# Latent value products among the rounds of the attention with two maps, outputs in one bank; two smaller reorderings

## The chip, the cores and the metric

The kernel runs on one core of one Trainium2 chip. TensorE (PE, its weight loads PEld) multiplies, VectorE (DVE), ScalarE (ACT) and GpSimd (POOL) do the rest, SyncE (SP) issues most DMAs. The metric is the device time of one execution in microseconds, median of the runs.

## The reference

One encoder layer over 512 prompt rows and 64 rows of a second request, which has 128 cached positions. What matters here:

```
z = rms(x) @ w_in                  # q_lat 384, ckv 256 + rotary key 32, dq, dk, dv, ga, gb 1024 each
q   = rms(q_lat) @ w_uq            # 8 heads x 96
ckv = rms(c_kv)                    # the second request: cached ckv ahead of it
k_nope = rms(ckv_all @ w_uk)       # 8 heads x 64
v_a    = ckv_all @ w_uv            # 8 heads x 128: the latent values
o_a = softmax(q k^T) v_a                                   # latent attention
o_b = rms((softmax(q1 k1^T) - lam softmax(q2 k2^T)) dv)    # attention with two maps
h = x + (sigmoid(ga) o_a + sigmoid(gb) o_b) @ w_out
h = h + moe(rms(h))                # 32 experts, top 2 of one group
h = h + sigmoid(rms(h) @ w_ple_gate) * (p @ w_ple_proj)
```

## The kernel before

Rows are held in five tiles, four of 128 prompt rows and one (`PT`) of 64; the cached positions are a sixth tile for keys and values. Five engine programs are written out by hand and run side by side; each engine goes through its own instructions in order, and semaphores (`wait_ge`) tie them together. There is no scheduler: the order in the code is the order on the engine.

The stages, one after the other on TensorE: twelve **input items** (`first`: column blocks of `w_in`, fp32 split into two halves and multiplied in three products); the **attention with two maps** (`attention("b", 2)`); the **latent stage** (`run(latent)`: keys `uk`, values `uv` in two halves of 512 columns, queries `uq` in two halves of 384); the **latent attention** (`attention("a", 1)`); the output projection and the router; sixteen pairs of **experts** whose weights stream in; the gate at the end.

The attention with two maps has 40 units: 8 heads with five row tiles each in the order 0, 3, `PT`, 2, 1. In round n TensorE forms the scores of unit n (`scores`), turns the probabilities of unit n - 3 (`turn_probs`) and sums the values of unit n - 4 (`values`). `scores(n)` waits for the exponentials of unit n - 2, since the score banks 0 to 3 are used in turn. `values` writes bank 4 or 5 in turn, and waits that unit n - 2 of that bank was read: by ScalarE (`square_out`, a square with a sum, `sqo_done`) and after it by VectorE (`gate_out`, `o_done`). In its round ScalarE copies the turned probabilities (`copy_turned`), squares the unit before (`square_out`) and takes exponentials (`exps`); VectorE takes maxima, combines the two maps (`combine`) and gates (`gate_out`).

In the latent stage `multiply` writes the product of row tile t to bank t; ScalarE copies it out (`copy_out`), for `uv` to one of six tiles in the buffer `raw`, and GpSimd sends those to `va_rows` in HBM, from where the latent attention loads them by head. `uk` and `uq` are normalised: squares on ScalarE, sums on VectorE, roots on GpSimd (`factors`), scaling on VectorE (`normalise`), then TensorE turns them (`transposes`) and VectorE copies the turned blocks to `kT` and `qT` (`copy_turned`). VectorE normalises all tiles of an item before it copies its turned blocks.

In the input items, ScalarE (`split_hi`) and VectorE (`split_lo`) make the halves of each granule (256 rows) of weights, in a ring of two; the second item's last granule is halved behind the squares and sums of the first item.

Among the experts, `project` adds the products of `w_ple_proj` for one row tile to a pair from `PROJ_FROM` on, `PROJ_SPLIT` is the pair behind which those weights are halved, `GATE_SPLIT` places the halving of `w_ple_gate`, and `LAST_FILL` says from which load on a weight slot is no longer refilled.

Of the kernel before, what the change touches and what calls it, by code (L numbers as in the profile page):

```python
# [24 lines left out]
P = 128  # L25
# [41 lines left out]
def plan():  # L67
# [18 lines left out]
    latent = [Item("uk", "norm", "w_uk", 0, 512, 2, TILES + 1, "ckv", False), uv[0], uq[0], uv[1], uq[1]]  # L86
    out = [Item("out", "residual", "w_out", 512 * half, 512, 8, TILES, "act", True, half) for half in range(2)]
    return first, latent, out
# [7 lines left out]
def trunk(nc, a, o):  # L96

    first, latent, outp = plan()
    phases = [first, latent, outp]
# [29 lines left out]
    LAG = {"b": 3, "a": 4}  # L129

# [22 lines left out]
    last_uq = len(first) + len(latent) - 1  # L153
# [8 lines left out]
    with ExitStack() as ctx:  # L162
# [263 lines left out]


# [965 lines left out]
        def _(pe):  # L1393
# [125 lines left out]
            def attention(ph, maps):  # L1519
# [40 lines left out]
                def values(n):  # L1560
# [4 lines left out]
                    if n >= 2:  # L1565
                        pe.wait_ge(o_done[ph], n - 1)
                        if ph == "b":
                            pe.wait_ge(sqo_done, n - 1)
                    kt_ = key_tiles(t)
                    for j, (slot, nk, _) in enumerate(kt_):  # L1570
                        mm = pe.matmul(acc[0:ROWS[t], 4 + n % 2, 0:VB], prT[0:nk, n % 2, j, 0:ROWS[t]],  # L1571
                                       vh[0:nk, hd % 2, slot, :], start=(j == 0), stop=(j == len(kt_) - 1))
                    mm.then_inc(pv_done[ph], 1)

                n_units = H * TILES
                lag = LAG[ph]
                for n in range(n_units + lag + 1):
# [9 lines left out]
                    if n > lag:  # L1587
                        values(n - lag - 1)

# [18 lines left out]
            pe.wait_ge(t_copied, copied[(last_uq - 2, TILES - 1, 0)] + 1)  # L1608
# [50 lines left out]
        def _(act):  # L1659
# [77 lines left out]
            def run(ph, halved=0):  # L1737

                ids = list(phase_items(ph))
                for i in ids + [ids[-1] + 1]:  # L1740
# [45 lines left out]
            def attention(ph, maps):  # L1786
# [31 lines left out]
                def square_out(n):  # L1818
# [6 lines left out]
                    act.activation(sq[0:rows, 0:VB], acc[0:rows, 4 + n % 2, 0:VB], ACT.Square,  # L1825
                                   scale=rsum[0:rows, 2 * (n % RSUM):2 * (n % RSUM) + 1], accum_out=ss_o[0:rows, t * H + hd:t * H + hd + 1]).then_inc(sqo_done, 1)

# [7 lines left out]
                for n in range(n_units + lag + 1):  # L1835
# [52 lines left out]
        def _(dve):  # L1888
# [183 lines left out]
            def run(ph, halved=0):  # L2072
                ids = list(phase_items(ph))
                for i in ids + [ids[-1] + 1, ids[-1] + 2]:
# [14 lines left out]
                    if i == 1:  # L2089
# [63 lines left out]
            def attention(ph, maps):  # L2153
# [41 lines left out]
                def gate_out(n):  # L2195
# [3 lines left out]
                    out = acc[0:rows, 4 + n % 2, 0:VB]  # L2199
# [77 lines left out]
        def _(pool):  # L2277
# [44 lines left out]
            def send(i):  # L2322
# [113 lines left out]
```

## Time and profile before

| what | us |
| --- | --- |
| median of 3 runs | 965.95 (964.81 to 966.0) |
| the profiled execution | 964.49 |
| its span, first to last instruction | 962.6 |
| input items | 0 to 332 |
| attention with two maps | 332 to 417.5 |
| latent stage | 417.6 to 477.5 |
| latent attention | 477.5 to 546 |
| output projection, router | 546 to 645 |
| experts | 645 to 884 |
| gate and stores | 884 to 962.6 |

The profile's rows name the engine, the line, the operation and the tiles, as output<-inputs. An idle time in square brackets stands before the row's own start, with what ended it. An fp32 product shows as two records on TensorE, so "x16" of 128x512 are eight products. A window's row gives its length, the busy time of each engine (with the number of instructions), the granted clock as a share of 2.4 GHz, the busy share of the DMA engines and what they moved. A product's end is modelled, so the difference of two starts is a better duration than the busy time of the first.

### The profile page before, as it was taken

To read this page: it belongs to the slowest core of one execution; us is meant where nothing else is said; L and a number is where in the kernel's file an instruction comes from. 1 tells how busy PE (TensorE), PEld (TensorE's weight loads), DVE (VectorE), ACT (ScalarE), POOL (GpSimd) and SP (SyncE) were. 2 spreads that over 40 slices of the span, in tenths; PEclk is the share of its full clock that TensorE was granted. 3 is DMA by queue.
4 is the path that set the end of the run, shared out by engine and by line. 5 is a ranking of instruction groups with operands and counts; after the bars stand their busy time and mean duration, and the time that the engine had idled before them with its cause. 6 is when DMAs were issued, how large, how long until landed. Compare 5 with 4: busy or idle time off the path is not lost.

```text
span 962.6 us, 13261 instructions
## 1 busy us (share of the span) xinstructions
PE 905.8 (94%) x4633; PEld 626.1 (65%) x4633; DVE 474.3 (49%) x1160; ACT 361.5 (38%) x845; POOL 202.9 (21%) x304
## 2 busy tenths in 40 slices
PE   8999999999999989999989999989998889988998
PEld 8977878787887767655567778863332334333886
DVE  3473373736557379938798645641111211222552
ACT  4532443324343379853457533201121211232221
POOL 1232230504030134475630010010111110100100
PEclk9999999999999999999999999999999999999999
DMA  7434242322222231101412368799999999995511
GB/s 214 147 106 143 70 129 74 117 87 65 88 68 65 101 109 47 31 2 67 135 62 60 69 219 328 256 352 358 418 418 418 418 418 418 418 418 234 197 55 44
DMA packets 80086, 179.10 MB, mean 186 GB/s; under 512 B 16850, under 2 KB 32260, under 8 KB 80020
## 3 DMA queue, kind: packets, MB, share of 16 engines
q1 hardware_dynamic: 71556, 160.27, 45.9%
q0 software_dynamic: 7424, 17.98, 5.0%
q8 instruction: 38, 0.62, 0.3%
q14 instruction: 28, 0.23, 0.1%
q10 hardware_dynamic: 1040, 0.00, 0.1%
HBM read 163.92 MB, written 21.64 MB: 193 GB/s over the span
## 4 chain that ended last, share of the span: by engine, by line
PE 37%; DMA 13%; DVE 3%; ACT 1%; issue 1%; SPq 0%; DVEq 0%; ACTq 0%; POOLq 0%
DMA raw_e<-in_w_ei 11%; PE acc L694 6%; PE acc L828 5%; PE acc L1421 5%; PE acc L1458 4%; PE acc L710 3%; PE acc L1571 2%; PE acc L1513 2%; PE tp L1404 2%; PE acc L1532 2%; DMA raw_e<-in_w_eo 1%; PE tp L1555 1%; PE acc L1634 1%; PE tp L683 1%; PE acc L1417 1%
## 5 line engine op out<-in xcount | busy, mean ns | idle before, releaser
L1421 PE MATMUL acc<-whi,lhi 128*128 128x512 f32 (+2 forms) x432 | 168.8, 391 | 3.6 <-DVE wlo L1901 3.5
L1421 PE MATMUL acc<-whi,llo 128*128 128x512 f32 (+2 forms) x432 | 165.8, 384 | 0.0
L1421 PE MATMUL acc<-wlo,lhi 128*128 128x512 f32 (+2 forms) x432 | 165.8, 384 | 0.0
L694 PE MATMUL acc<-raw_e,xT 128*64 128x512 f32 x500 | 118.1, 604 | 17.0 <-DMA raw_e<-in_w_ei 15.4
L1677 ACT ACTIVATE whi<-raw,gcol 128x512 fp32r<-128x512 f32 (+2 forms) x96 | 61.7, 690 | 115.2 <-issue 113.1
L694 PEld LDWEIGHTS acc<-raw_e,xT 128*64 128x64 f32 x500 | 36.4, 138 | 93.5 <-issue 91.6
L1421 PEld LDWEIGHTS acc<-whi,lhi 128*128 128x128 f32 x432 | 81.3, 188 | 21.7 <-DVE wlo L1901 5.8
L1421 PEld LDWEIGHTS acc<-whi,llo 128*128 128x128 f32 x432 | 81.3, 188 | 16.6
L1421 PEld LDWEIGHTS acc<-wlo,lhi 128*128 128x128 f32 x432 | 81.4, 188 | 15.5
L1901 DVE SCALAR_TENSOR_TENSOR wlo<-raw,gcol,whi 128x512 fp32r<-128x512 f32 (+2 forms) x96 | 64.8, 716 | 47.8 <-ACT whi L1677 47.8
L2318 POOL TENSOR_TENSOR small<-small,neghalf 128x8 f32<-128x8 f32 (+2 forms) x46 | 69.0, 1500 | 3.8
L1799 ACT ACTIVATE pr<-acc,small 128x128 f32<-128x128 f32 (+4 forms) x120 | 59.6, 504 | 14.5 <-DVE small L2162 13.7
L710 PE MATMUL acc<-raw_e,gT 128*64 128x512 f32 x256 | 59.2, 600 | 6.2 <-ACT gT L855 5.0
L1571 PE MATMUL acc<-vh,prT 128*128 128x128 f32 (+2 forms) x384 | 60.5, 284 | 4.5 <-ACT prT L1810 2.5
L1107 DVE TENSOR_TENSOR gg<-acc,gg 128x256 f32<-128x256 f32 x16 | 6.8, 424 | 114.4 <-ACT gg L851 114.4
L1241 POOL DMA_INDIRECT y_rows<-zs,dst_row x16 | 16.0, 1002 | 203.6 <-DVE zs L1111 203.6
L1571 PEld LDWEIGHTS acc<-vh,prT 128*128 128x128 f32 (+2 forms) x384 | 47.1, 183 | 13.1 <-issue 6.8
L2315 POOL TENSOR_SCALAR small<-small 128x8 f32<-128x8 f32 (+2 forms) x61 | 15.0, 245 | 187.7 <-DVE small L1966 183.5
L2288 POOL TENSOR_SCALAR small<-small 128x1 f32<-128x1 f32 x55 | 15.6, 284 | 173.8 <-ACT rt L1877 52.1
L2162 DVE TENSOR_REDUCE small<-acc 128x2 f32<-128x256 f32 (+9 forms) x80 | 48.5, 607 | 4.2 <-PE acc L1541 1.7
L851 ACT ACTIVATE gg<-acc 128x256 f32<-128x256 f32 x16 | 6.1, 384 | 115.3 <-PE acc L694 115.3
L828 PE MATMUL acc<-wp_hi,h_halves 128*128 128x512 f32 x144 | 47.6, 398 | 0.0
(269 smaller groups left out, 1532.8 us busy)
## 6 DMA issues: line engine op xcount, KB each, us to landing
raw_e<-in_w_ei SPq DMA_DIRECT2D x125, 512.0 KB, 15.5
raw_e<-in_w_eo SPq DMA_DIRECT2D x64, 512.0 KB, 16.0
raw<-in_w_in SPq DMA_DIRECT2D x40, 512.0 KB, 3.5
raw<-in_w_out SPq DMA_DIRECT2D x8, 512.0 KB, 6.0
wp_raw<-in_w_ple_gate SPq DMA_DIRECT2D x8, 512.0 KB, 12.0
raw_e<-y_rows SPq DMA_DIRECT2D x4, 1024.0 KB, 8.0
va_rows<-raw POOLq DMA_DIRECT2D x12, 256.0 KB, 3.1
vh<-va_rows SPq DMA_DIRECT2D x8, 384.0 KB, 3.5
```

Of the source, the lines that this page charges most:

```text
L694: mm = pe.matmul(acc[rows, 0, :], xT[:, 2 * c + k, rows], tile_in(slots[2 * c + b])[:, 512 * k:512 * k + 512], start=(c == 0 and k == 0), ...
L710: mm = pe.matmul(acc[rows, 2 + 2 * j + half, :], gT[:, c - 4, rows], tile_in(slots[2 * c + b])[:, 512 * half:512 * half + 512], start=(c = ...
L828: mm = pe.matmul(acc[:, 2 * (u % 3) + half, :], h_half(x, u)[:, k, :], (wp_hi, wp_lo)[w][:, k, 512 * half:512 * half + 512], start=(k + x ...
L1404: last = pe.transpose(tp[0:cols, bank, j * P:j * P + rows], src, ident[0:rows, 0:rows])
L1421: mm = pe.matmul(bank, x, W[w], start=(kk == 0 and x is hi and w == 0), stop=(kk == c.kt - 1 and x is lo))
L1458: mm = pe.matmul(bank, L[:, k, t * P:t * P + P], W[:, k, c.col:c.col + c.width], start=(k == 0), stop=(k == c.kt - 1))
L1571: mm = pe.matmul(acc[0:ROWS[t], 4 + n % 2, 0:VB], prT[0:nk, n % 2, j, 0:ROWS[t]], vh[0:nk, hd % 2, slot, :], start=(j == 0), stop=(j == le ...
L1677: ins = act.activation(w_halves(i, g)[0][:, k, 0:c.width], raw[:, n % RAW, k, 0:c.width], ACT.Copy, scale=gcol[:, 2 * g + k:2 * g + k + 1])
L1799: act.activation(probs(ph, n, c)[0:rows, 0:nk], acc[0:rows, b, 0:nk], ACT.Exp, bias=negmax[0:rows, b:b + 1], accum_out=sums[0:rows, b:b + ...
L1901: ins = dve.scalar_tensor_tensor(w_halves(i, g)[1][:, k, 0:c.width], raw[:, n % RAW, k, 0:c.width], gcol[:, 2 * g + k:2 * g + k + 1], w_ha ...
L2162: dve.tensor_reduce(negmax[0:rows, b:b + maps], acc[0:rows, b:b + maps, 0:nk], AX.X, ALU.max, negate=True).then_inc(nm_done[ph], 1)
L2318: pool.tensor_tensor(r_z[m % 2][:, n], ss_z[m % 2][:, n], neghalf[:, 0:total], ALU.pow).then_inc(rstd_done, 1)
```

## The change

The latent values leave the latent stage. They become a phase of their own, `vals`, without a stage: in `attention("b", 2)` TensorE does one of their 24 inner products (12 tiles, two each) behind `values`, in 24 of the rounds 6 to 39 (6, 7, 8, 10, 11, 13, 14, 16, 17, 19, 20, 22, 23, 24, 26, 27, 29, 30, 32, 33, 35, 36, 38, 39), all in bank 5; ScalarE copies a finished tile out one round later, between `square_out` and `exps`, and GpSimd sends it. A tile's first product waits (`z_copied`) until the tile before is copied out. The value sums of the attention are left with bank 4 alone, so each waits for the square and the gate of the unit just before. Among the experts, projections move from pairs 9 to 13 to pairs 8 to 12, their weights' halving from pair 7 to pair 6, the first four gate halvings stand behind pair 13 together, and the slots' last loads follow. In the second input item, the last halving moves ahead of two of the five squares and sums, and of all the scaling of the first item.

```diff
-    latent = [Item("uk", "norm", "w_uk", 0, 512, 2, TILES + 1, "ckv", False), uv[0], uq[0], uv[1], uq[1]]
+    latent = [Item("uk", "norm", "w_uk", 0, 512, 2, TILES + 1, "ckv", False), uq[0], uq[1]]
...
+    VALUES_FROM, VALUES_ROUNDS = 6, 35
...
-    PROJ_SPLIT, PROJ_FROM, TAIL_FILL = 7, 9, 36
-    LAST_FILL = {**{t: 100 for t in range(TILES)}, **{17 + k: 144 + 24 * (k // 4) for k in range(8)}}
-    GATE_SPLIT = {FIXED - 4: range(0, 2), FIXED - 3: range(2, 4)}
+    VALUE_TILES = [(start[id(vals)] + j, t) for j in range(2) for t in range(TILES + 1)]
+    VALUE_AT = {}
+    for m in range(2 * len(VALUE_TILES)):
+        VALUE_AT.setdefault(VALUES_FROM + m * VALUES_ROUNDS // (2 * len(VALUE_TILES)), []).append((m // 2, m % 2))
+    PROJ_SPLIT, PROJ_FROM, TAIL_FILL = 6, 8, 36
+    LAST_FILL = {**{t: 88 for t in range(TILES)}, **{17 + k: 156 + 12 * (k // 4) for k in range(8)}}
+    GATE_SPLIT = {FIXED - 3: range(0, 4)}
...
+        def out_bank(ph, n):
+            return 4 if ph == "b" else 4 + n % 2
...
-                    if n >= 2:
+                    if ph == "b" and n:
+                        pe.wait_ge(o_done[ph], n)
+                        pe.wait_ge(sqo_done, n)
+                    elif n >= 2:
                         pe.wait_ge(o_done[ph], n - 1)
-                        if ph == "b":
-                            pe.wait_ge(sqo_done, n - 1)
...
+                def value_rows(m, k):
+                    i, t = VALUE_TILES[m]
+                    c = items[i]
+                    if m and not k:
+                        pe.wait_ge(z_copied, units[VALUE_TILES[m - 1]] + 1)
...
+                        mm = pe.matmul(acc[:, 5, 0:c.width], ckvT[:, k, t * P:t * P + P],
+                                       w_uv[:, k, c.col:c.col + c.width], start=(k == 0), stop=(k == 1))
+                    if k:
+                        mm.then_inc(z_done, 1)
...
                     if n > lag:
                         values(n - lag - 1)
+                    if ph == "b" and n == VALUES_FROM:
+                        pe.wait_ge(ld_wu, 48)
+                    for m, k in VALUE_AT.get(n, ()) if ph == "b" else ():
+                        value_rows(m, k)
...
                         squares(0, range(0, 2))
                         split_hi(1, 2)
-                        squares(0, range(2, TILES))
+                        squares(0, range(2, 3))
                         split_hi(1, 3)
+                        squares(0, range(3, TILES))
...
                     if n > lag and ph == "b":
                         square_out(n - lag - 1)
+                    for m, k in VALUE_AT.get(n - 1, ()) if ph == "b" else ():
+                        if k:
+                            value_out(m)
                     if n < n_units:
                         exps(n)
...
-                        sums_of(0, range(2, TILES))
-                        finish(0, range(0, 3))
+                        sums_of(0, range(2, 3))
                         split_lo(1, 3)
-                        finish(0, range(3, TILES))
+                        sums_of(0, range(3, TILES))
+                        finish(0, range(0, TILES))
```

TensorE in round 11 of the attention with two maps, before: the scores, the turned probabilities, the value sums of unit 7, and the next round's first scores.

```order
L1537 MATMUL acc<-kT,qT 128x512 [waits exp_done_b]
L1537 MATMUL acc<-kT,qT 128x512
L1541 MATMUL acc<-mask 128x64 x2
L1555 MATMUL tp<-ident,pr 128x128 [waits pt_copied,comb_done_b]
L1555 MATMUL tp<-ident,pr 128x128 x2
L1571 MATMUL acc<-vh,prT 64x128 [waits sqo_done,o_done_b,pt_copied]
L1571 MATMUL acc<-vh,prT 64x128
L1537 MATMUL acc<-kT,qT 64x192 [waits exp_done_b]
```

The same round with the change:

```order
L1545 MATMUL acc<-kT,qT 128x512 [waits exp_done_b]
L1545 MATMUL acc<-kT,qT 128x512
L1549 MATMUL acc<-mask 128x64 x2
L1563 MATMUL tp<-ident,pr 128x128 [waits pt_copied,comb_done_b]
L1563 MATMUL tp<-ident,pr 128x128 x2
L1580 MATMUL acc<-vh,prT 64x128 [waits sqo_done,o_done_b,pt_copied]
L1580 MATMUL acc<-vh,prT 64x128
L1596 MATMUL acc<-w_uv,ckvT 128x512 [waits z_copied]
L1545 MATMUL acc<-kT,qT 64x192 [waits exp_done_b]
```

A value product stands behind the value sums, with a wait of its own; the sums' waits have the same names, but count one unit further.

ScalarE in the same round, with the change: turned probabilities, the square of unit 7, the copy of a tile of latent values, the exponentials.

```order
L1841 ACTIVATE prT<-tp 128x384 [waits pv_done_b,t_done]
L1856 ACTIVATE sq,small<-acc,small 64x128 [waits comb_done_b,sqo_done,pv_done_b]
L1869 ACTIVATE raw<-acc 128x512 [waits outz1,z_done]
L1830 ACTIVATE pr,small<-acc,small 128x512 [waits t_done,nm_done_b]
L1830 ACTIVATE pr,small<-acc,small 128x512
```

The third row is new; it stood in the latent stage.

TensorE in the latent stage, ahead of the first query products, before: the last two tiles of the first value half.

```order
L1454 MATMUL acc<-w_uv,ckvT 64x256 [waits z_copied]
L1454 MATMUL acc<-w_uv,ckvT 64x256 x3
L1458 MATMUL acc<-w_uv,ckvT 128x512 [waits z_copied]
L1458 MATMUL acc<-w_uv,ckvT 128x512
L1458 MATMUL acc<-w_uq,q_latT 128x384 [waits z_copied]
L1458 MATMUL acc<-w_uq,q_latT 128x384 x2
```

With the change the key products stand there:

```order
L1462 MATMUL acc<-w_uk,ckvT 64x256 [waits z_copied]
L1462 MATMUL acc<-w_uk,ckvT 64x256 x3
L1466 MATMUL acc<-w_uk,ckvT 128x512 [waits z_copied]
L1466 MATMUL acc<-w_uk,ckvT 128x512
L1466 MATMUL acc<-w_uq,q_latT 128x384 [waits z_copied]
L1466 MATMUL acc<-w_uq,q_latT 128x384 x2
```

The queries follow the keys directly; the second value half ahead of the second query half is gone in the same way. VectorE's instructions of the latent stage and of both attentions keep their order.

## Rows read from the trace of the kernel before

**Rows 1.** The page: busy us, share of the span and instructions of each engine.

```profile
PE 905.8 (94%) x4633; PEld 626.1 (65%) x4633; DVE 474.3 (49%) x1160; ACT 361.5 (38%) x845; POOL 202.9 (21%) x304
```

**Rows 2.** Windows: length; busy PE, PEld, DVE, ACT, POOL; clock, DMA share, GB/s; three stages.

```profile
362.60:372.40 9.80, 9.06 (x74) 6.76 (x73) 8.98 (x26) 8.75 (x37) 4.36 (x11) 1.00 0.14 41
...
420.00:450.00 30.00, 29.22 (x110) 14.71 (x109) 15.95 (x29) 13.29 (x27) 23.21 (x20) 1.00 0.15 54
...
670.00:800.00 130.00, 117.27 (x553) 45.84 (x554) 21.64 (x35) 22.66 (x45) 19.13 (x18) 1.00 1.03 418
```

**Rows 3.** Waits, 345 to 415 us: total us, times, longest us.

```profile
PEld acc L1537 <- ACT pr L1799: 7.5, 13, 0.7
...
PE acc L1537 <- ACT pr L1799: 5.0, 13, 0.5
```

**Rows 4.** Timeline of TensorE, latent stage: start, us, operation, idle time before it.

```profile
427.45 7.03 PE L1458 MATMUL acc<-w_uv,ckvT 128*128 128x512 f32 x16
...
434.41 1.08 PE L1454 MATMUL acc<-w_uv,ckvT 128*64 128x256 f32 x8
...
435.42 1.99 PE L1458 MATMUL acc<-w_uv,ckvT 128*128 128x512 f32 x4
...
437.24 7.91 PE L1458 MATMUL acc<-w_uq,q_latT 128*128 128x384 f32 x24
```

**Rows 5.** Timeline of VectorE, latent stage.

```profile
436.69 0.68 DVE L2008 TENSOR_TENSOR zs<-zs,small 128x512 f32<-128x512 f32 x1
...
445.70 0.40 DVE L2020 COPY qz<-krope 128x256 f32<-128x256 f32 x1
...
446.88 1.28 DVE L1925 COPY kT<-tp 96x512 f32<-96x512 f32 x2 [0.78 <-PE tp L1404]
...
455.25 0.60 DVE L1966 TENSOR_REDUCE small<-sq 128x4 f32<-128x256 f32 x2
...
471.21 0.29 DVE L1980 TENSOR_TENSOR zs<-rot 128x128 f32<-128x128 f32 x1
...
473.75 1.28 DVE L1925 COPY qT<-tp 96x512 f32<-96x512 f32 x2 [2.26 <-PE tp L1404]
```

**Rows 6.** Timeline of ScalarE: a square of the attention, a copy of value products.

```profile
373.17 0.38 ACT L1825 ACTIVATE sq<-acc,small 128x128 f32<-128x128 f32 x1
...
438.65 0.60 ACT L1722 ACTIVATE raw<-acc 128x512 f32<-128x512 f32 x1
```

**Rows 7.** Timelines, attention with two maps: value sums (TensorE) and gates (VectorE).

```profile
373.56 1.16 PE L1571 MATMUL acc<-vh,prT 128*128 128x128 f32 x8
...
374.09 0.34 DVE L2203 SCALAR_TENSOR_TENSOR gates<-acc,small,gates 128x128 f32<-128x128 f32 x1
...
415.08 1.42 PE L1571 MATMUL acc<-vh,prT 128*128 128x128 f32 x10
...
415.37 0.34 DVE L2203 SCALAR_TENSOR_TENSOR gates<-acc,small,gates 64x128 f32<-64x128 f32 x1 [0.39 <-ACT sq L1825]
...
416.59 0.35 DVE L2203 SCALAR_TENSOR_TENSOR gates<-acc,small,gates 128x128 f32<-128x128 f32 x1 [0.87 <-PE acc L1571]
...
417.13 0.35 DVE L2203 SCALAR_TENSOR_TENSOR gates<-acc,small,gates 128x128 f32<-128x128 f32 x1 [0.19 <-ACT sq L1825]
```

**Rows 8.** A window with its granted clock, and two pieces of the chain.

```profile
640.00:650.00 10.00, 7.02 (x30) 4.43 (x30) 0.69 (x1) 1.88 (x2) 1.99 (x2) 0.83 0.83 274
...
647.13 8.53 PE acc L694 x32
...
661.17 6.87 PE acc L694 x32
```

**Rows 9.** Timelines of TensorE and VectorE, second input item.

```profile
48.87 0.40 PE L1421 MATMUL acc<-whi,lhi 128*128 128x288 f32 x1 [1.63 <-DVE wlo L1901]
...
46.29 1.67 DVE L1997 SCALAR_TENSOR_TENSOR zs<-zs,small,gq_lat 128x384 f32<-128x384 f32 x3
```

**Rows 10.** The chain: the projecting products of one pair.

```profile
782.41 2.79 PE acc L744 x12
```

More of the change, by code:

```diff
@@ L85, in plan @@
     uv = [Item("uv", "store", "w_uv", 512 * half, 512, 2, TILES + 1, "ckv", False, half) for half in range(2)]
-    latent = [Item("uk", "norm", "w_uk", 0, 512, 2, TILES + 1, "ckv", False), uv[0], uq[0], uv[1], uq[1]]
+    latent = [Item("uk", "norm", "w_uk", 0, 512, 2, TILES + 1, "ckv", False), uq[0], uq[1]]
     out = [Item("out", "residual", "w_out", 512 * half, 512, 8, TILES, "act", True, half) for half in range(2)]
-    return first, latent, out
+    return first, uv, latent, out
 def number(keys):
@@ L96, in trunk @@
 def trunk(nc, a, o):
-    first, latent, outp = plan()
-    phases = [first, latent, outp]
+    first, vals, latent, outp = plan()
+    phases = [first, vals, latent, outp]
     items = [c for ph in phases for c in ph]
@@ L152, in trunk @@
     tgroups += [("attn_b", n, 0) for n in range(H * TILES)]
-    last_uq = len(first) + len(latent) - 1
+    last_uq = start[id(outp)] - 1
     tgroups += [(i, t, s) for i in range(len(first), last_uq) for t in range(items[i].tiles) for s in range(subs(i))]
@@ L1607, in _ @@
             pe.wait_ge(z_copied, units[(start[id(outp)] - 1, TILES - 1)] + 1)
-            pe.wait_ge(t_copied, copied[(last_uq - 2, TILES - 1, 0)] + 1)
+            pe.wait_ge(t_copied, copied[(last_uq - 1, TILES - 1, 0)] + 1)
             pe.wait_ge(ld_mask, 16 * 2 * PT)
@@ L1824, in square_out, with value_out @@
                     act.wait_ge(comb_done[ph], n + 1)
-                    act.activation(sq[0:rows, 0:VB], acc[0:rows, 4 + n % 2, 0:VB], ACT.Square,
+                    act.activation(sq[0:rows, 0:VB], acc[0:rows, out_bank(ph, n), 0:VB], ACT.Square,
                                    scale=rsum[0:rows, 2 * (n % RSUM):2 * (n % RSUM) + 1], accum_out=ss_o[0:rows, t * H + hd:t * H + hd + 1]).then_inc(sqo_done, 1)
+                def value_out(m):
+                    i, t = VALUE_TILES[m]
+                    act.wait_ge(z_done, units[(i, t)] + 1)
+                    act.wait_ge(outz[t], 16 * out_count(i - 1, t))
+                    if t == PT:
+                        wide = items[i].width // 2
+                        for b in range(2):
+                            ins = act.activation(uv_tile(t)[0:DEC, wide * b:wide * b + wide],
+                                                 acc[DEC * b:DEC * b + DEC, 5, 0:wide], ACT.Copy)
+                    else:
+                        ins = act.activation(uv_tile(t), acc[:, 5, :], ACT.Copy)
+                    ins.then_inc(z_copied, 1)
                 def copy_queries(t):
@@ L2198, in gate_out @@
                     dve.wait_ge(pv_done[ph], n + 1)
-                    out = acc[0:rows, 4 + n % 2, 0:VB]
+                    out = acc[0:rows, out_bank(ph, n), 0:VB]
                     if ph == "b":
@@ L2320, in factors, with send @@
                     pool.wait_ge(rstd_done, y_norm[(i, t)] + 1)
-            def send(i):
+            def send(i, tiles=None):
                 c = items[i]
@@ L2326, in send @@
                     return
-                for t in range(c.tiles):
+                for t in tiles or range(c.tiles):
                     if c.kind == "norm":
@@ L2354, in _ @@
                 pool.wait_ge(ro_done, n + 1)
+                for m, k in VALUE_AT.get(n + LAG["b"], ()):
+                    if k:
+                        send(VALUE_TILES[m][0], [VALUE_TILES[m][1]])
             pool.wait_ge(s_done["b"], H * TILES)
```

9 lines of the change are left out of this document (8 added, 1 removed).

## The prediction

> **What bounds the kernel now.** I read the page first: TensorE is busy 94% of the span [rows 1]. An average over stages says little about two of them, so I read the busy times stage by stage next [rows 2]. In one head of the attention with two maps (9.80 us, five units) TensorE is busy 9.06, ScalarE 8.75 and VectorE 8.98: three engines within 4% of each other, TensorE first. The waits of that stage [rows 3] show what its missing 0.74 us is: the score products wait for the exponentials, 5.0 us in 13 waits over some seven heads (7.5 us as the weight loads see it). In the latent stage TensorE is busy 29.22 of 30 us [rows 2], which looks as if whatever leaves TensorE there leaves the time. The stage's other chain must be read before that is believed: VectorE's rows [rows 5]. From the experts' second stretch on, the transfers run at 418 GB/s and share 1.03 [rows 2]; there the DMA sets the pace, and everything before it moves the end one for one.
>
> **The change, part by part.**
>
> *The value products enter the attention.* What is moved is 24 products on TensorE, 12 copies out on ScalarE and 12 transfers issued by GpSimd. Their TensorE time has rows [rows 4]: four tiles in 427.45 to 434.41 (6.96 us), the short tile in 434.41 to 435.42 (1.01), the cached tile in 435.42 to 437.24 (1.82), so 9.8 us a half and **19.6 us** for both. TensorE reaches them at the end of 24 of the rounds 6 to 39. What can they hide in? Only in TensorE's waits there, between 5.0 and 7.5 us [rows 3]; I take 6.5, since longer queues of products also cover the weight-load side. The ScalarE copies, 12 of 0.60 us [rows 6], come to 7.2 us over seven heads, 1.03 a head, and lift ScalarE to 9.8 of a head that will then last about 12; they cost nothing by their length. GpSimd's issues wait behind nothing that TensorE needs.
>
> *The new wait on bank 5.* The products have one bank. The first product of a tile waits until ScalarE has copied the tile before. In six of eleven cases (rounds 8, 11, 14, 17, 20, 23) that copy is in the very same round: TensorE finishes the value sums of a unit, ScalarE then squares them, which takes 0.34 to the next start, and only then copies, 0.60 [rows 6]; with the two handovers (about 0.25, from the idle 0.19 beside 417.13 [rows 7] and a little for the way back) TensorE stands **1.2 us**. Queued behind the waiting product are the next unit's scores, so the whole round stands. Six times 1.2 is 7.2 us; the bounds are 0.95 (no handover) and 1.5. In the other five cases a round lies between, and ScalarE is done.
>
> *The single output bank.* Now a unit's value sums must wait for the square and the gate of the unit before. Before, they need not: the sums at 373.56 run while the preceding unit's gate is only at 374.09 to 374.43 [rows 7], so as things stand this one would come 0.87 late. But a round that carries a product of 0.87 us (8 of them in the 6.96 us above) gives VectorE that much more time, and then the gate is early. Stepping rounds 25 to 30 with these durations I find 0.2 and 0.36 us of wait in six rounds, 1.5 us over the 16 rounds of that kind, and none in rounds 10 to 15, where the other wait already holds TensorE back. At the end of the stage no scores lie between: the last two units' sums run as one block from 415.08 [rows 7]; the next to last would wait for the gate ending at 415.71 (0.63 late), the last, which starts about 0.83 into the block (6 of its 10 records), for the one ending at 416.94 (1.03 late). With about 0.5 for the first rounds I put 2.2. Together 3.7; bounds 1.0 and 7.5.
>
> Here the Trainium skill speaks against the change: "Perfetto Trace Analysis", section "Optimizing Tensor Performance", wants independent groups of products to rotate through banks so that emptying one overlaps filling the next. By that rule every unit would pay, which is the second rival below; the rounds stepped say that most do not.
>
> The stage therefore grows by 19.6 + 7.2 + 3.7 - 6.5 = **24.0 us**.
>
> *The latent stage loses them.* VectorE's order there does not change, and its rows make an almost unbroken chain: normalising the keys from 436.69 to 446.10, copying turned keys from 446.88, sums from 455.25, normalising to 471.50, copying turned queries from 473.75 [rows 5]. Its start hangs on the key products, which are not moved. TensorE is what it waits for only twice: 446.10 to 446.88, and 2.26 us before 473.75. So of 19.6 us removed only **3.0 us** come back; the rest turns into idle TensorE, about 439 to 446 and 465 to 471. Such idleness costs clock: granted 0.83 in 640 to 650 [rows 8], with the lower of the two levels (1.2 GHz) in part of it after TensorE had stood waiting, and 32 records of products beginning in it took 8.53 us against 6.87 later, 1.66 more. Two such dips could cost 0 to 3.3; since VectorE leads, I take 1.0. Net -2.0, bounds -3.0 and +0.3.
>
> *The third square.* TensorE waits 1.63 us at 48.87 for the last halving of the latent keys' weights; VectorE does 1.67 us of normalising just ahead of that halving [rows 9]. Moved ahead, the halving is done at about 45.0, and TensorE needs it at 47.2. The wait goes; what is late next is the halving after it, needed only after another pass of products. **-1.6 us**, bounds -1.7 and 0.
>
> *The experts' part.* Projections one pair earlier, five slots given up twelve loads earlier, four kept twelve longer, gate halvings all behind pair 13: the DMA is full in this stretch [rows 2], and neither bytes nor their order change. The cover is the transfers; were it gone, the price would be one pair's projecting products in the open, 2.79 us [rows 10]. I take 0.
>
> The sum is +24.0 - 2.0 - 1.6 = +20.4. The profiled execution took 964.49 us, so 984.9; the median of the runs lies 1.46 above it, and the forecast is **986.4 us**. Its own range from the bounds: +14.1 (19.6 - 7.5 + 5.7 + 1.0 - 3.0 - 1.7) gives 980.0, +31.4 (19.6 - 5.0 + 9.0 + 7.5 + 0.3) gives 997.4.
>
> **The rivals.** *The new waits don't bite*: ScalarE and VectorE run far enough ahead once rounds are longer, and the products cost only 19.6 - 7.5; with -3.0 and -1.6 that is +7.5, or 973.4. For it speaks that ScalarE has two rounds' worth of lead on the exponentials; against it, that the square and the copy are behind the sums of the same round in ScalarE's order. *The single bank holds every unit*: half of the 0.87 of the shown pair at each of 40 units, 17.4 in place of 3.7, +34.1, or 1000. Against it: rounds get longer. *The other side, faster*: TensorE's busy time is not its load. Weight loads fill only 6.76 of 9.80 us [rows 2], 3.04 free a head, 21.3 in seven heads; if that is room, products and waits vanish in it, and -3.0 - 1.6 is left, 961.4. It decides once over about 29 us of the 30.5 us added in the stage are hidden in this way or in the waits. Against it: in 420 to 450, where these very products run without a gap, the loads also fill only 14.71 of 30 us, so free load time is no room for fp32 products. The Trainium skill has it the other way: "Perfetto Trace Analysis", section "Identifying the Most-Contended Engine", calls weight-load time the measure of TensorE's headroom and matmul busy time a poor one; this stretch of the trace does not agree. *The latent stage is TensorE's after all* and gives back all 19.6: +24.0 - 19.6 - 1.6 = +2.8, 968.8. VectorE's chain speaks against it. That the change does not move the products is excluded by the order of instructions.
>
> **How the numbers follow.** Forecast 0.72, waits that don't bite 0.11, bank at every unit 0.07, faster 0.05, latent stage in full 0.03, anything near nothing 0.02. Slower by over 0.2%, about what a measurement of this kernel tells from no change, 0.93; within it 0.02; faster 0.05. The range takes the forecast's own, 980.0 to 997.4, and reaches down over the first rival: 972 to 997 leaves some two in ten out.
>
> **What would show it.** Right: a head of the attention with two maps lasts about 14 us in the first half, where the copies hold TensorE, and about 12 later; copies of value tiles on ScalarE release TensorE six times for a good 1 us; the stage is 24 us longer; the latent stage begins later but is only 2 to 3 us shorter, with TensorE idle in two blocks and VectorE without gaps; the wait at 48.87 is gone; the transfers still run at 418 GB/s. Wrong: a head under 11.5 us, or a latent stage shorter by 10 us or more, or a clock that stays low into the second attention.

## The result and the profile after

The changed kernel takes 996.61 us (median of 4 runs, 994.60 to 997.32), the kernel before 965.98 beside it (4 runs, 964.81 to 968.05): ratio 1.0321, 95% interval 1.0300 to 1.0341, so 30.6 us slower. The forecast was 986.4 in a range of 972 to 997. The sign and the waits are the predicted ones; the size is 10 us short, and the time lies only just inside the top of the range. By the traces the forecast is short by more, 32.3 against 20.4: it added the 1.46 us by which the profiled execution of the kernel before lies below its median, and the changed kernel's profiled execution (996.72) lies 0.11 above its own. That the time is still inside the range is in part luck.

A table of stages says where to look. Its marks are starts that both traces have: VectorE's first maximum of the attention with two maps, the first key product, the first scores of the latent attention, the first turned output of the second attention, the first turned tokens.

| stage (us) | before | after | difference | predicted |
| --- | --- | --- | --- | --- |
| input items | 333.02 | 330.62 | -2.4 | -1.6 |
| attention with two maps | 84.56 | 116.27 | **+31.7** | +24.0 |
| latent stage | 59.91 | 60.64 | **+0.7** | -2.0 |
| latent attention | 68.90 | 69.78 | +0.9 | 0 |
| output projection, router | 98.71 | 100.42 | +1.7 | 0 |
| experts to the end | 317.50 | 317.17 | -0.3 | 0 |
| span | 962.6 | 994.9 | +32.3 | +20.4 |

The page of the changed kernel, busy us of each engine (beside [rows 1]), then TensorE's clock as granted, in 40 slices of 24.9 us, 9 being the full one:

```profile
PE 920.4 (93%) x4633; PEld 630.6 (63%) x4633; DVE 476.8 (48%) x1160; ACT 362.2 (36%) x845; POOL 199.8 (20%) x304
...
PEclk9999999999999999999879999989999999999999
```

The same 4633 records keep TensorE busy 14.6 us longer. The rest of the 32.3, 17.7 us, is time in which it stands. The dips of the clock in slices 20 and 21 of the line lie at about 473 to 522 us, latent stage and start of the latent attention, the one in slice 27 in the router.

What TensorE waits for in the attention with two maps, after (338 to 446 us; total, times, longest):

```profile
PE acc L1580 <- DVE gates L2250: 4.9, 8, 1.0
PE acc L1596 <- ACT raw L1869: 4.4, 4, 1.3
PE acc L1596 <- ACT raw L1866: 1.2, 1, 1.2
...
PE acc L1592 <- ACT raw L1869: 1.0, 1, 1.0
```

L1580 are value sums, waiting for the gate of the unit before (VectorE's last reading of their bank), since both have bank 4. L1592 and L1596 are value products, waiting for ScalarE's copy, since all have bank 5: six waits, 6.6 us. The exponentials' 5.0 us in 13 waits between 345 and 415 [rows 3] are gone from that stretch. The heads of the stage, by the starts of VectorE's maxima, last 15.4, 15.5, 12.8, 15.8, 12.3 and 12.7 us from the second to the seventh. The third and the fifth hold two of the copies' waits each, the second and the fourth one; the second has a dip of the clock besides, of which more below.

One such wait in TensorE's timeline (after), and what ScalarE does meanwhile:

```profile
378.25 0.83 PE L1580 MATMUL acc<-vh,prT 128*128 128x128 f32 x6
380.12 0.65 PE L1592 MATMUL acc<-w_uv,ckvT 128*64 128x256 f32 x4 [1.03 <-ACT raw L1869]
...
379.12 0.37 ACT L1856 ACTIVATE sq<-acc,small 128x128 f32<-128x128 f32 x1 [0.29 <-PE acc L1580]
...
379.48 0.59 ACT L1869 ACTIVATE raw<-acc 128x512 f32<-128x512 f32 x1
```

The value sums end at 379.08, the square starts at once, the copy comes behind it at 379.48, and the product starts at 380.12. That is the chain that the prediction wrote down, handovers included.

The latent stage after, TensorE and then VectorE:

```profile
446.89 9.36 PE L1466 MATMUL acc<-w_uk,ckvT 128*128 128x512 f32 x16 [1.05 <-DVE gates L2250]
...
469.91 1.08 PE L1412 MATMUL tp<-ident,pr 128*96 128x128 f32 x8 [1.87 <-DVE pr L2067]
478.24 5.27 PE L1412 MATMUL tp<-ident,pr 128*96 128x128 f32 x24 [7.25 <-DVE kT L1972]
...
503.74 2.99 PE L1412 MATMUL tp<-ident,zs 128*96 128x128 f32 x12 [6.40 <-DVE qT L1972]
507.53 4.91 PE L1540 MATMUL acc<-kT,qT 128*128 128x128 f32 x8 [0.80 <-ACT zs L1744]
...
467.64 0.69 DVE L2013 TENSOR_REDUCE small<-sq 128x8 f32<-128x512 f32 x1 [0.76 <-ACT sq L1765]
468.24 0.68 DVE L2055 TENSOR_TENSOR zs<-zs,small 128x512 f32<-128x512 f32 x1
...
479.34 0.69 DVE L1972 COPY kT<-tp 96x512 f32<-96x512 f32 x1 [0.65 <-PE tp L1412]
```

The key products and the first scores in the kernel before, and a window of the changed kernel (its granted clock, third from the end, is the lower level):

```profile
417.58 7.11 PE L1458 MATMUL acc<-w_uk,ckvT 128*128 128x512 f32 x16 [1.08 <-DVE gates L2203]
...
477.49 2.66 PE L1532 MATMUL acc<-kT,qT 128*128 128x128 f32 x8 [0.80 <-ACT zs L1714]
...
445.00:450.00 5.00, 3.95 (x8) 2.06 (x8) 0.35 (x1) 0.46 (x2) 3.44 (x4) 0.50 0.00 0
```

TensorE stands in the two predicted blocks, 7.25 and 6.40 us. But the key products, ahead of both, take 9.36 us where the kernel before has 7.11 for the same records, and the first scores behind the stage 4.91 where it has 2.66. VectorE now also waits on TensorE's slow turns (0.65 at 479.34), so its chain is not without gaps.

The router's +1.7 is clock as well. Its products and the idle products behind them (after, then before) take 1.66 us longer; the granted clock is 0.69 in 650 to 660, and 0.86 in 620 to 630 before. Nothing was edited there, and what lengthened the dip is not shown.

```profile
648.50 2.78 PE L1664 MATMUL acc<-w_r,raw 128*128 128x36 f32 x16 [0.83 <-ACT raw L1929]
651.08 5.37 PE L1521 MATMUL acc<-rope,ident 128*128 128x256 f32 x12
...
617.60 1.99 PE L1634 MATMUL acc<-w_r,raw 128*128 128x36 f32 x16 [0.83 <-ACT raw L1882]
619.40 4.50 PE L1513 MATMUL acc<-rope,ident 128*128 128x256 f32 x12
```

The transfers' window, 700 to 830 us, shows the pace of [rows 2] (418 GB/s):

```profile
700.00:830.00 130.00, 119.14 (x569) 47.08 (x566) 22.34 (x36) 23.21 (x47) 19.12 (x18) 1.00 1.03 418
```

### The profile page after: what moved, and what is told of

Same layout as the page of the kernel before. It is cut to its first block, busy times and chain, and to the rows that moved or that the text cites. A ratio compares the mean times of both kernels' runs of the same rounds, so it can differ in the third digit from the quotient of the medians.

```text
span 994.9 us, 13261 instructions
## 1 busy us (share of the span) xinstructions
PE 920.4 (93%) x4633; PEld 630.6 (63%) x4633; DVE 476.8 (48%) x1160; ACT 362.2 (36%) x845; POOL 199.8 (20%) x304
## 4 chain that ended last, share of the span: by engine, by line
PE 34%; DMA 13%; DVE 5%; ACT 2%; issue 1%; SPq 0%; ACTq 0%; DVEq 0%; POOLq 0%
DMA raw_e<-in_w_ei 11%; PE acc L702 6%; PE acc L836 5%; PE acc L1429 4%; PE acc L718 3%; PE acc L1580 3%; PE acc L1521 2%; PE acc L1540 2%; PE tp L1412 2%; DMA raw_e<-in_w_eo 1%; PE acc L1466 1%; PE acc L1664 1%; PE tp L1563 1%; PE tp L691 1%; DVE small L2013 1%
## 5 line engine op out<-in xcount | busy, mean ns | idle before, releaser
L1429 PEld LDWEIGHTS acc<-wlo,lhi 128*128 128x128 f32 x432 | 81.3, 188 | 15.5
L1580 PE MATMUL acc<-vh,prT 128*128 128x128 f32 (+2 forms) x384 | 62.3, 289 | 8.0 <-DVE gates L2250 4.9
L2209 DVE TENSOR_REDUCE small<-acc 128x2 f32<-128x256 f32 (+9 forms) x80 | 48.8, 610 | 26.8 <-PE acc L1549 20.4
L1580 PEld LDWEIGHTS acc<-vh,prT 128*128 128x128 f32 (+2 forms) x384 | 48.2, 186 | 17.9 <-issue 13.6
L2335 POOL TENSOR_SCALAR small<-small 128x1 f32<-128x1 f32 x55 | 12.2, 222 | 197.6 <-ACT sq L1856 71.4
## 6 DMA issues: line engine op xcount, KB each, us to landing
raw_e<-in_w_ei SPq DMA_DIRECT2D x125, 512.0 KB, 15.8
wp_raw<-in_w_ple_gate SPq DMA_DIRECT2D x8, 512.0 KB, 12.3
```

Of the source, the lines that this page charges most:

```text
L1429: mm = pe.matmul(bank, x, W[w], start=(kk == 0 and x is hi and w == 0), stop=(kk == c.kt - 1 and x is lo))
L1580: mm = pe.matmul(acc[0:ROWS[t], out_bank(ph, n), 0:VB], prT[0:nk, n % 2, j, 0:ROWS[t]], vh[0:nk, hd % 2, slot, :], start=(j == 0), stop=(j ...
L2209: dve.tensor_reduce(negmax[0:rows, b:b + maps], acc[0:rows, b:b + maps, 0:nk], AX.X, ALU.max, negate=True).then_inc(nm_done[ph], 1)
```

## The experiments

The kernel before was timed beside every one (medians 964.4 to 965.0); by the ratio above the changed kernel stands at 995 to 996 on that scale.

**The halving behind three squares, alone**, on the kernel before:

```diff
-                        squares(0, range(2, TILES))
+                        squares(0, range(2, 3))
                         split_hi(1, 3)
+                        squares(0, range(3, TILES))
```

(and the same on VectorE: sums of tile 2, the halving, the other sums, all normalising).

> The kernel before with only the halving behind three squares. The prediction's step says -1.6 us, 964.4. The trace of the changed kernel shows the first VectorE maximum of the attention with two maps at 330.62 in place of 333.02, which says -2.4, 963.6. Rival: what the first stage gains is given back later, at a transfer or in the second attention, and the time stays at 966.0.

> The kernel before with only the halving behind three squares, in more rounds: 962.6 in the first comparison, ratio 0.997. If that is real, 0.997 again, within 0.0015.

Measured: 962.58 (6 runs), ratio 0.9970, interval 0.9957 to 0.9983; again 963.22 (12 runs), 0.9984, interval 0.9970 to 0.9997. A gain of 1.5 to 2.9 us that isn't given back: it passes through to the end. The first maximum comes at 331.0 in both traces, 2.0 earlier than before.

**The single output bank, alone**, on the kernel before: the edit of the change at value sums, square and gate, with no product moved.

```diff
-                    if n >= 2:
-                        pe.wait_ge(o_done[ph], n - 1)
-                        if ph == "b":
-                            pe.wait_ge(sqo_done, n - 1)
+                    if ph == "b" and n:
+                        pe.wait_ge(o_done[ph], n)
+                        pe.wait_ge(sqo_done, n)
+                    elif n >= 2:
+                        pe.wait_ge(o_done[ph], n - 1)
...
-                        mm = pe.matmul(acc[0:ROWS[t], 4 + n % 2, 0:VB], prT
+                        mm = pe.matmul(acc[0:ROWS[t], out_bank(ph, n), 0:VB], prT
```

> The kernel before with only the value sums of the attention with two maps in one bank; no value product moves, no round gets longer. The rule with which the prediction costed the bank (a gate comes 0.87 us late in the shown pair, half of that at each of 40 units, 17.4, where rounds are short) less the exponentials' waits of 5.0 that it swallows says +12, about 978. Rival: the gates are as early here as in the changed kernel, where the trace shows 4.9 us of waits for them, and the waits for exponentials vanish behind them: 966 to 971.

Measured: 977.58, ratio 1.0135 (1.0119 to 1.0152), +12.6. Its waits (332 to 445 us):

```profile
PE acc L1575 <- DVE gates L2207: 10.4, 18, 1.0
...
PE acc L1540 <- ACT pr L1803: 0.4, 2, 0.2
```

The stage takes 94.67 us (+10.1), a head 10.75 (9.80 before). With short rounds the gates are late in 18 units, 10.4 us; the exponentials' waits fall by 4.9 in this window. The other 4.6 of the 10.1 stand in no list of waits. They are in the turned probabilities ahead of the value sums, which take 17.8 us to the next start over the stage and 13.2 in the kernel before. One such place, TensorE and VectorE here, then TensorE before:

```profile
362.52 0.33 PE L1558 MATMUL tp<-ident,pr 128*128 128x128 f32 x1
362.95 0.68 PE L1575 MATMUL acc<-vh,prT 128*128 128x128 f32 x4
...
362.51 0.35 DVE L2207 SCALAR_TENSOR_TENSOR gates<-acc,small,gates 128x128 f32<-128x128 f32 x1
...
360.43 0.33 PE L1555 MATMUL tp<-ident,pr 128*128 128x128 f32 x1
360.60 0.61 PE L1571 MATMUL acc<-vh,prT 128*128 128x128 f32 x4
```

The sums start 0.43 us behind the turned probabilities in place of 0.17, and 0.09 behind the gate's end at 362.86: a gate's wait too short to be listed. So the bank alone costs 15.0 us. In the changed kernel it is 4.9 listed and 1.3 of this kind (14.5 for 13.2): the long rounds do hide more than half, as the prediction had it.

One thing was not expected: the key products behind the stage take 12.51 us to the next item in place of 9.87, with no empty latent stage there, at a granted clock of 0.82 in 430 to 440 (1.00 in the kernel before). What this kernel adds ahead of them are the gates' waits. So the total agrees with the expected +12 in part by chance: 2.6 of the 12.6 are these products.

**The copies' waits.** First the products spaced so that no tile's first one falls into the round of the copy before it:

```diff
-        VALUE_AT.setdefault(VALUES_FROM + m * VALUES_ROUNDS // (2 * len(VALUE_TILES)), []).append((m // 2, m % 2))
+        VALUE_AT.setdefault(VALUES_FROM + 3 * (m // 2) + m % 2, []).append((m // 2, m % 2))
```

> The changed kernel with the products of tile m in rounds 6 + 3m and 7 + 3m, so that no tile's first product falls into the round of the copy before it. If the six waits for those copies (6.6 us in the trace) are time that nothing else would take, they vanish and the time is 990. Rival: the output bank's gates or the exponentials hold TensorE instead, and it stays within 2 us of 996.6.

Measured: 986.97, ratio 1.0223 (1.0206 to 1.0240), below the expected 990. The stage takes 106.59, 9.7 less than in the changed kernel; the copies' waits are gone, the gates' are the same 4.9 in 8. So 6.6 of the 9.7 is that wait. Another 1.7 is clock, estimated from the granted share of the window 340 to 350, 0.83 in the changed kernel (first line) and 1.00 here; 0.5 is the products (21.8 for 22.2), and 0.9 is not attributed.

```profile
340.00:350.00 10.00, 8.97 (x50) 6.05 (x51) 5.01 (x15) 5.42 (x23) 2.23 (x6) 0.83 0.08 18
...
340.00:350.00 10.00, 8.38 (x54) 5.02 (x52) 5.62 (x16) 5.92 (x25) 2.24 (x6) 1.00 0.20 47
...
PE acc L1580 <- DVE gates L2250: 4.9, 8, 1.1
```

Then the same wait removed in another way, the copy ahead of the square on ScalarE:

```diff
+                    for m, k in VALUE_AT.get(n - 1, ()) if ph == "b" else ():
+                        if k:
+                            value_out(m)
                     if n > lag and ph == "b":
                         square_out(n - lag - 1)
-                    for m, k in VALUE_AT.get(n - 1, ()) if ph == "b" else ():
-                        if k:
-                            value_out(m)
```

> The changed kernel with ScalarE's copy of a value tile ahead of the square of the same round. The prediction has the six waits come from the copy standing behind the square, which stands behind the value sums. If so, the copy runs beside the sums, the waits shrink from 6.6 to about 1 us in all, and the time falls by 5 to 6, to about 990. Rival: the square then comes later in twelve rounds, the gate behind it as well, and the output bank takes it back: 995 or more.

Measured: 990.75, ratio 1.0266 (1.0241 to 1.0291).

```profile
PE acc L1580 <- DVE gates L2250: 6.0, 10, 1.1
PE acc L1596 <- ACT raw L1869: 2.1, 4, 1.0
...
PE acc L1592 <- ACT raw L1869: 0.3, 1, 0.3
```

The copies' waits fall from 6.6 to 2.4, so the place behind the square is indeed what makes them; the gates' rise by 1.1, from 4.9, which is the rival's part. This execution, too, has no dip of the clock in the stage, which takes 111.44 us: of the 4.8 it gains, 3.1 are waits and 1.7 the clock. That the total meets the expected 990 is in part owed to the latter.

**The price of a product.** Both products of a tile in one round, every third one:

```diff
+        VALUE_AT.setdefault(VALUES_FROM + 3 * (m // 2), []).append((m // 2, m % 2))
```

> As the run with every third round, but both products of a tile stand together in round 6 + 3m. In the changed kernel a product of 128x512 takes 0.95 to 1.06 us to the next start, in the latent stage of the kernel before 0.87. If the surplus is the price of standing alone among products of other shapes, half of it goes: 12 x 0.1 to 0.15, 1 to 2 us below the run with every third round. If it belongs to each product, no difference. Rival: the long round makes ScalarE's copy late for the turn behind it, and it is 1 to 3 us slower.

Measured: 991.96, ratio 1.0276 (1.0259 to 1.0294), 5.0 slower than the run with every third round. The products do what was expected. One alone in its round (every third round, first fence) takes 0.96 us to the next start, two together (second fence) 1.81 us, 0.96 + 0.85:

```profile
353.88 1.02 PE L1596 MATMUL acc<-w_uv,ckvT 128*128 128x512 f32 x2
354.84 0.49 PE L1545 MATMUL acc<-kT,qT 64*128 64x128 f32 x4
```

```profile
353.33 1.88 PE L1596 MATMUL acc<-w_uv,ckvT 128*128 128x512 f32 x4
355.14 0.49 PE L1545 MATMUL acc<-kT,qT 64*128 64x128 f32 x4
```

All 24 come to 21.8 us alone and 20.4 in pairs. But two rounds of three are short again, and what they hid comes back: gates 7.5 us in 14 waits (4.9 in 8), exponentials 1.4 (0.4). Less the 1.4 that the products gain, these come to 2.2 of the 5.0. Another 2.6 is in the turned probabilities and the value sums, which take longer to the next start without a listed wait; how much of it is gates is not shown. The rival was right on the sign; its cause, a late copy, appears in none of these waits.

Products of 64 columns in place of 512 (all of 128 rows but the first tile's):

```diff
-                        mm = pe.matmul(acc[:, 5, 0:c.width], ckvT[:, k, t * P:t * P + P],
-                                       w_uv[:, k, c.col:c.col + c.width], start=(k == 0), stop=(k == 1))
+                        nw = 64 if m else c.width
+                        mm = pe.matmul(acc[:, 5, 0:nw], ckvT[:, k, t * P:t * P + P],
+                                       w_uv[:, k, c.col:c.col + nw], start=(k == 0), stop=(k == 1))
```

> The changed kernel with the value products of 128 rows (but for the very first) 64 columns wide in place of 512: most of the latent values are left out of the computation, all waits, copies and transfers stay. 18 products should take some 0.25 us in place of 0.95 to 1.06, about 14 us less of TensorE. If terms add, that is 982. If long rounds are what hides the output bank's waits (10.4 us in 18 waits with that bank alone, 4.9 in 8 in the changed kernel), they come back with short rounds: 986 to 988.

Measured: 990.77 in the median, ratio 1.0271 (1.0248 to 1.0294), neither of the two. The profiled execution is nearer: span 985.8, the stage 104.99, 11.3 less than in the changed kernel. The products fell by 12.0 (22.2 to 10.2), the gates' waits rose by 2.1 (7.0 in 12), and the stage has no dip before 430. That supports the substitution in the stage. The three other runs are 3 us above the profiled one, and no trace shows where. Their granted clock is 0.975 to 0.977 over the whole execution, the profiled one's 0.981; 0.005 of 989 us is, as an estimate, some 5 us of TensorE's time, so the clock could account for the 3; where it fell is not shown. As a total, the run is inconclusive.

**The clock.** The changed kernel, with idle products (128x256 into bank 5, read by nobody) where TensorE stands:

```diff
+                    if ph == "b" and n > n_units + 1:
+                        pe.wait_ge(z_copied, units[VALUE_TILES[-1]] + 1)
+                        keep_busy(2, 5)
                     if n > lag:
                         values(n - lag - 1)
...
+                if ph == "b":
+                    keep_busy(3, 5)
...
+                    if i == start[id(latent)] and t < 2:
+                        pe.wait_ge(z_copied, units[(i, TILES)] + 1)
+                        keep_busy((4, 15)[t], 5)
+                    if i == start[id(latent)] + 1 and 1 <= t < 3:
+                        keep_busy((0, 2, 13)[t], 5)
                     pe.wait_ge(y_done, y_index[(i, t)] + 1)
```

> The changed kernel with TensorE given idle products (128x256 into bank 5, nobody reads them) where it stands idle: 2 in each of the last two rounds of the attention with two maps and 3 behind them, 19 ahead of the turns of the keys, 15 among the turns of the queries. If the lower clock is what took back the gain of the latent stage, the key products take 9.9 us again (12.1 in the changed kernel, 9.87 before), the latent stage about 56.9 (60.64), the 3.0 us shorter that the prediction costed before clock, and the latent attention 68.9 (69.78): 992 in all. Rival: the clock is only seen beside VectorE's chain and sets nothing there, and only the key products gain: 994 to 995.

> Both: products every third round and the idle products. If they add, 987.0 less 2.6 (key products 12.5 to 9.9), less the rest of the latent stage and 0.9 of the latent attention: about 982. Rival as for the run with idle products alone: 984.5.

Measured: 988.17, ratio 1.0245 (1.0214 to 1.0276), and 983.14, ratio 1.0183 (1.0154 to 1.0212). The second lies between what was expected and its rival, and its interval holds both. TensorE in the latent stage of the first one:

```profile
446.46 7.03 PE L1466 MATMUL acc<-w_uk,ckvT 128*128 128x512 f32 x16
...
468.07 6.64 PE L1526 MATMUL acc<-rope,ident 128*128 128x256 f32 x30
475.50 1.15 PE L1412 MATMUL tp<-ident,pr 128*96 128x128 f32 x8 [0.78 <-DVE kT L1982]
...
493.44 5.78 PE L1526 MATMUL acc<-rope,ident 128*128 128x256 f32 x26
...
502.90 2.66 PE L1545 MATMUL acc<-kT,qT 128*128 128x128 f32 x8 [0.80 <-ACT zs L1754]
```

Key products 7.03, turns 1.15, first scores 2.66: the numbers of the kernel before. The latent stage takes 56.44 us (56.46 in the second run), the latent attention 68.91 (70.46 in the second run, whose clock dips once within it). In all seven traces with the single bank and without idle products the key products take 11.4 to 12.6 us to the next item, in both with them 9.8: the idle products remove the dip there. So the removed products did give back 3.5 us (59.91 - 56.44), and the low clock had taken back 4.2 (60.64 - 56.44), besides 0.9 of the latent attention. The first run is 2 to 3 us better than these stages explain (0.6 + 4.2 + 0.9 of 8.3 in the traces). The rest lies in the router, 98.47 for 100.42, and the experts, where nothing was edited and where two traces of the halving's kernel differ by 1.8 as well. In the router it goes with the clock, 1.00 here where the changed kernel has 0.69 in 650 to 660.

**Is the dip in the attention the code's?** The changed kernel once more:

> The changed kernel once more, beside the kernels of this call: 995 to 997 by its first runs. Its profiled execution showed the lower clock for some 3.4 us within the attention with two maps (b stage 116.3), which of the variants with the same rounds some show and some don't. If the dip belongs to the code, it is here again; if to the execution, it may be gone, and the stage is then about 114.

Measured: 995.89 (4 runs, 995.38 to 998.24), ratio 1.0320 (1.0295 to 1.0344); the dip is there again, 340 to 350 at 0.83, and the stage takes 115.88. It isn't settled by that. The three runs without a trace have a granted clock of 0.979 over the execution, the profiled one 0.977 at 998.24 us, and they are 1.9 to 2.9 us shorter; whether it is this dip that they lack is not shown. These are TensorE's rows at its start, from the changed kernel and from the one with the copy first, which issue the same up to here:

```profile
342.19 2.04 PE L1580 MATMUL acc<-vh,prT 128*128 128x128 f32 x8 [0.35 <-DVE gates L2250]
344.16 1.83 PE L1545 MATMUL acc<-kT,qT 64*128 64x512 f32 x4
```

```profile
343.11 1.13 PE L1580 MATMUL acc<-vh,prT 128*128 128x128 f32 x8 [0.34 <-DVE gates L2250]
344.17 1.13 PE L1545 MATMUL acc<-kT,qT 64*128 64x512 f32 x4
```

The same wait ahead, the same products, and half the clock in one and not in the other. Of the nine profiled executions with the single bank four show the dip (both of the changed kernel, both with idle products), of the five without it none. The products themselves aren't needed: it starts ahead of the first of them. What decides it was not found.

**The experts' part, alone**, on the kernel before:

```diff
-    PROJ_SPLIT, PROJ_FROM, TAIL_FILL = 7, 9, 36
-    LAST_FILL = {**{t: 100 for t in range(TILES)}, **{17 + k: 144 + 24 * (k // 4) for k in range(8)}}
-    GATE_SPLIT = {FIXED - 4: range(0, 2), FIXED - 3: range(2, 4)}
+    PROJ_SPLIT, PROJ_FROM, TAIL_FILL = 6, 8, 36
+    LAST_FILL = {**{t: 88 for t in range(TILES)}, **{17 + k: 156 + 12 * (k // 4) for k in range(8)}}
+    GATE_SPLIT = {FIXED - 3: range(0, 4)}
```

> The kernel before with only the experts' part: projections a pair earlier, slots given up at other loads, all four gate halvings behind pair 13. The prediction says 0: 965 to 966. Rival: the pair's projecting products come into the open, +2.8, 968; or the halvings behind one pair hold the gate product, +1 to 2.

Measured: 964.55 (10 runs), ratio 1.0003 (0.9991 to 1.0016). No difference, as costed.

**A version that beats both kernels.** The halving behind three squares, with four more idle products ahead of the first turned tokens (`keep_busy(16, 1)` becomes `keep_busy(20, 1)`):

> The same with four more idle products ahead of the first turned tokens, where TensorE stands 1.92 us and the following 32 records of expert products run in part at the lower clock (8.78 us where 6.87 is seen at the full one). If TensorE sets the pace there, up to 1.7 us less, 961. Rival: transfers set the pace from there on, and it is within 0.5 us of the run without.

Measured: 961.57 (10 runs), ratio 0.9963 (0.9950 to 0.9976), against 963.22 (0.9970 to 0.9997) for the halving alone beside it. Faster than both kernels of the case. Whether the idle products have a part in it stays open: the intervals overlap, and the 32 records of expert products take 7.09 us with them, but 8.78 and 7.09 in the two traces without.

## Why the prediction came out right in sign and 10 us short

Point by point, in the order of its steps:

- **Products, 19.6 predicted, 22.2 measured.** The step that failed is the choice of the duration. It was read where the same products follow one another [rows 4]. Alone among products of other shapes each costs 0.95 to 1.06 to the next start, and in pairs the second one 0.85 again. +2.6.
- **The copies' waits, 7.2 predicted, 6.6 measured**, in six, of 1.0 to 1.3. Right, and shown by two kernels, one that removes them and one that shrinks them to 2.4 in another way.
- **The single bank, 3.7 predicted, 4.9 measured in listed waits**, of which 2.4 in the last two value sums and the one ahead of them (2.2 costed, with the first rounds), and 1.3 in waits too short to be listed. Right in kind; alone it costs 15.0, and the long rounds hide the rest. +2.5. The Trainium skill, "Perfetto Trace Analysis", section "Optimizing Tensor Performance", has the rule that independent groups of products should rotate through banks. The run with the bank alone agrees (+12.6 us). That by this rule every unit would pay is the prediction's reading, and the changed kernel's 8 listed waits in 40 units do not bear it out.
- **Absorbed waits, 6.5 predicted, 5.0 measured.** The step took a value between the two ends of [rows 3]; TensorE's own row was the right one. +1.5.
- **Clock within the attention: not in the sum.** +1.7, from 0.83 granted in 340 to 350; the rows at 342.19 and 344.16 alone are 1.6 longer than their like in the kernel with the copy first. With it the terms come to 22.2 + 6.6 + 4.9 + 1.3 - 5.0 + 1.7 = 31.7, the stage's difference (smaller waits that came, 0.6, and went, 0.5, are left out). Why this execution has the dip is open, as said above.
- **Latent stage, -3.0 of VectorE's chain and +1.0 of clock predicted; -3.5 and +4.2 measured.** The first is right, and is seen only once the clock is kept up. (VectorE waits on TensorE not "only twice" there: seven more waits of 0.20 to 0.26 us are in its rows, and four of 0.65 on ScalarE's squares. They stay in the run with idle products, so nothing hung on it.) The second is the worst-sized term: two dips were costed inside the empty blocks at 0 to 3.3, and 1.0 was taken because VectorE leads. But half of the 4.2 (12.12 - 9.80 = 2.3) lies in the key products, ahead of the blocks, behind TensorE's gate waits at the end of the attention, and those products do set VectorE's start. The bound of +0.3 for the stage was passed, at +0.7; the other traces of the changed kernel and its variants without idle products have it from -0.1 to +1.4.
- **Latent attention, 0 predicted, +0.9 measured**: its first scores begin at the low clock that the second block left. The listed sign "a clock that stays low into the second attention" came true.
- **Third square, -1.6 predicted**: the wait at 48.87 [rows 9] is gone, and the halvings' waits of the first stage fall from 3.5 us in all to 1.9. The traces say -2.4 here, -1.4 to -1.9 in a second trace of the changed kernel and its variants without idle products, and -2.0 alone; the ratios of the two runs say -1.5 and -2.9. Right.
- **Router +1.7, experts -0.3, predicted 0.** The router's is clock, in code that was not edited, and the kernels' own executions differ by as much; the experts' part alone makes no difference. Right for the edit.
- **The median, +1.46 predicted, -0.11 measured.** The offset of one execution of the kernel before was taken for the changed kernel's as well. It brought the forecast 1.5 us nearer to the measured time than its terms had.

The rivals: waits that don't bite (973.4) fell with the waits seen; a bank that holds every unit (1000) gives nearly the time that came, but for another reason, since its waits are 6.2 with the unlisted ones, and not 17.4; weight-load time as room fell, with 22.2 us of products in the open; the latent stage giving back all 19.6 fell at 3.5. On weight-load time the prediction left something out: the Trainium skill, "Perfetto Trace Analysis", section "Identifying the Most-Contended Engine", names it beside MFU, the share of the peak arithmetic rate. No run here took MFU.

## What to carry to other kernels

Work that is moved off a stage's busiest engine saves only what the stage's other chain leaves, and an engine emptied in that way can lose its clock: here 3.5 us came back and 4.2 went. A product's price depends on its neighbours, so take it from a row where it stands as it will stand. One bank in place of two is paid in short rounds, and whatever lengthens some rounds only (the pairs) brings the price back in the others.

## What the runs showed of the hardware that was not expected

- An fp32 product of 128x512 takes 0.96 us alone among other shapes and 0.85 behind one of its own.
- TensorE's clock fell to half (granted 0.50 in 445 to 450, the level of 1.2 GHz) behind the gates' waits of 0.67 to 1.05 us at the end of the attention, and the key products of the changed kernel took 12.12 us in place of 9.80 with idle products in those waits.
- The same instructions behind the same wait of 0.34 to 0.35 us ran at half clock in one execution and at full clock in another (2.04 and 1.13 us for eight records).
